# A two-layer diffusion backbone: each layer split into a context pass and a latent pass, with the expert lookups of one beside the mixer of the next

## The chip, the cores and the metric

The kernel runs on one core of one Trainium2 chip, in fp32 throughout. The metric is the device time of one execution in microseconds (us); lower is better. The whole network is one launch.

## The reference

Two layers work on 512 latent tokens and 256 context tokens of width 1024. Per stream and layer:

```
h   = rmsnorm(x) * (1 + sc1) + sh1
y_i = one of four mixers of h @ w_in  (conv with 31 taps, retention, mLSTM, windowed attention)
acc = sum_i sigmoid(gate_i) * (y_i @ w_branch_i)
x   = x + ga1 * (acc @ w_out)
h2  = rmsnorm(x) * (1 + sc2) + sh2
q   = (h2 @ wq), 8 heads x 2 halves;  s = q @ keys.T (128 keys each)
the 16 best of the 16 x 16 sums of both halves' best name 16 of 16384 experts per head
x   = x + ga2 * sum_k softmax_k * gelu(h2 . u[expert_k]) * v[expert_k]      (PEER)
```

Context tokens read only context. Latent tokens read the context through four things: the retention state and the mLSTM state at its end (both directions), and its attention keys and values. In layer 1 the context's own output is not needed, only what the latents read of it. So layer 0 has six blocks of 128 tokens through PEER (2 context, 4 latent) and layer 1 has four.

## The kernel before

Everything runs in stages, and `Engine.stage` makes every engine wait until all engines have ended the stage ahead: mod, then per layer norm, ret (conv and retention), mlstm, attn, merge, out, peerq, route, peer, then final. A stage does context and latents together: a projection (`project`, L502) multiplies each weight column group with 256 context tokens and then with 512 latent tokens. SP streams weights through a ring of four slots of 1 MB. VectorE (DVE) does the conv taps (L989, L993), ScalarE (ACT) the functions, GpSimd (POOL) the gathers.

PEER handles a block of 128 tokens as 128 slots (8 heads of 16 experts). For each slot POOL gathers 128 rows of u (L1993) and of v (L2006), 512 KB each, by an indirect DMA; rings hold 8 u and 6 v tiles. DVE makes the dot product of a u tile with the tokens (L1580), PE sums the v tiles in banks 6 and 7 with four matmuls per slot on four column groups (`v_sum`, L847), one block behind the u's. While DVE does the dots of a block it also searches the next block's experts (`route_part`, L1424 to L1510). The search for a layer's first block stands in the stage peerq: PE projects the first block's queries (part 0), makes its scores (L814), then projects the rest (part 1), and DVE searches meanwhile. X and all scores stay in SBUF. At the end of a block `scaled_sum` (L1562) and `added_sum` (L1570) add the result, with a DMA between that turns its layout.

## Time and profile before

| what | us |
|---|---|
| median of 3 runs (7191.13 to 7218.54) | 7211.33 |
| the profiled execution, its own time | 7216.01 |
| its span, first to last instruction | 7214.1 |
| mod (0 to 155) | 155 |
| layer 0 ahead of PEER (155 to 2076) | 1921 |
| layer 0 PEER, six blocks (2076 to 4251) | 2175 |
| layer 1 ahead of PEER (4251 to 5721) | 1470 |
| layer 1 PEER, four blocks (5721 to 7182) | 1461 |
| final (7182 to 7214) | 32 |

The stretches are read from where the first instruction of a stage's lines starts, and they sum to the span. A stretch outside PEER moves little data and keeps PE busy; a PEER stretch moves data all the time, and PE mostly waits.

### The profile page before, as it was taken

How to read it: one execution, taken by the hardware profiler on the slowest of the kernel's cores; microseconds unless marked ns; L12 is line 12 of the kernel's file. 1: busy time of each engine (PE TensorE's matmuls, PEld its weight loads, DVE VectorE, ACT ScalarE, POOL GpSimd, SP SyncE). 2: the span in 40 equal slices, each digit the busy share in tenths (PEclk: the TensorE clock that was granted, in tenths of full speed). 3: DMA queues.
4: the chain of work that ended last, by engine and by line, in shares of the span. 5: the costliest groups of instructions: out<-in, count | busy, mean ns of one | idle time of the engine just before them, and what ended most of it. 6: DMA issues, size and time to landing. Idle time of an engine off the chain costs nothing. (4 is left out here: it accounts for less than half of the span.)

```text
span 7214.1 us, 59935 instructions
## 1 busy us (share of the span) xinstructions
PE 4410.1 (61%) x21612; PEld 2245.1 (31%) x21612; DVE 3469.4 (48%) x7499; ACT 507.4 (7%) x1090; POOL 2774.3 (38%) x2627
## 2 busy tenths in 40 slices
PE   3868789999940343333344558788999703433446
PEld 1545657655720000000000114465645500000001
DVE  1565545111458656575644215444412586565440
ACT  0101012000110000000000010111200100000000
POOL 0000000000037777777777730000000177777775
PEclk7879885999975555555555559888599855555555
DMA  8101110112248999999999961021022489999998
GB/s 334 35 18 36 62 32 1 59 53 73 82 154 300 371 393 371 386 374 382 367 395 409 392 251 42 30 74 33 9 96 96 154 276 382 388 385 367 405 401 322
DMA packets 564248, 1585.09 MB, mean 220 GB/s; under 512 B 76416, under 2 KB 215680, under 8 KB 563824
## 3 DMA queue, kind: packets, MB, share of 16 engines
q0 software_dynamic: 374032, 1363.67, 49.9%
q1 hardware_dynamic: 189920, 217.59, 9.2%
q8 instruction: 172, 2.82, 0.2%
q14 instruction: 124, 1.02, 0.0%
HBM read 1571.37 MB, written 4.44 MB: 218 GB/s over the span
## 5 line engine op out<-in xcount | busy, mean ns | idle before, releaser
L847 PE MATMUL bank<-arena 128*32 128x256 f32 x10240 | 1367.8, 628 | 1781.1 <-DMA arena<-in_peer_v,arena 1773.4
L1993 POOL DMA_INDIRECT arena<-in_peer_u,arena x1280 | 1387.1, 1084 | 2428.4 <-issue 2333.7
L1580 DVE CUSTOM_DVE_ANT_0 arena<-arena 128x1024 f32<-128x1024 f32 x1280 | 1552.9, 1224 | 1159.6 <-DMA arena<-in_peer_u,arena 1141.4
L2006 POOL DMA_INDIRECT arena<-in_peer_v,arena x1280 | 1352.6, 1057 | 434.8 <-issue 354.1
L847 PEld LDWEIGHTS bank<-arena 128*32 128x32 f32 x10240 | 257.7, 140 | 2882.1 <-DMA arena<-in_peer_v,arena 2864.1
L502 PE MATMUL bank<-arena 128*128 128x512 f32 (+3 forms) x2880 | 937.1, 488 | 9.0 <-ACT arena L1741 4.2
L502 PEld LDWEIGHTS bank<-arena 128*128 128x128 f32 x2880 | 533.9, 193 | 405.7 <-issue 337.1
L767 PE MATMUL bank<-arena 128*128 128x512 f32 (+1 forms) x1536 | 570.4, 525 | 1.7 <-PE bank L732 1.7
L767 PEld LDWEIGHTS bank<-arena 128*128 128x128 f32 x1536 | 294.3, 192 | 261.7 <-issue 245.3
L1930 POOL DMA_DIRECT2D arena<-in_mlstm_gate_b x8 | 4.1, 523 | 821.8 <-DVE arena L1084 821.8
L836 PE MATMUL bank<-arena 128*128 128x128 f32 x20 | 9.1, 453 | 480.6 <-DVE arena L1493 335.0
L1360 DVE TENSOR_TENSOR arena<-bank,arena 128x256 f32<-128x256 f32 (+1 forms) x72 | 43.4, 603 | 535.2 <-PE bank L772 535.2
L772 PE MATMUL bank<-arena 128*128 128x512 f32 (+1 forms) x768 | 290.6, 521 | 0.0
L1888 ACT ACTIVATE arena<-arena 128x16 f32<-128x16 f32 x80 | 17.4, 217 | 3146.4 <-DVE arena L1580 3146.4
L513 PE MATMUL bank<-arena 128*128 128x256 f32 (+1 forms) x960 | 193.0, 364 | 42.9 <-DVE arena L899 42.9
L993 DVE SCALAR_TENSOR_TENSOR arena<-arena 128x512 f32<-128x512 f32 (+1 forms) x360 | 207.0, 656 | 0.0
L513 PEld LDWEIGHTS bank<-arena 128*128 128x128 f32 x960 | 170.7, 194 | 67.7 <-DVE arena L899 43.7
L1562 DVE TENSOR_TENSOR arena<-bank,arena 128x512 f32<-128x512 f32 x20 | 12.9, 686 | 363.6 <-PE bank L847 363.6
L772 PEld LDWEIGHTS bank<-arena 128*128 128x128 f32 x768 | 145.9, 190 | 129.1 <-issue 122.4
L1930 POOL DMA_DIRECT2D arena<-mlstm_rows x24 | 12.8, 536 | 421.4 <-DVE arena L1253 139.0
L836 PEld LDWEIGHTS bank<-arena 128*128 128x128 f32 x20 | 3.6, 179 | 493.1 <-issue 486.3
L725 PEld LDWEIGHTS bank<-arena 128*128 128x128 f32 x640 | 145.8, 333 | 0.0
(264 smaller groups left out, 4326.6 us busy)
## 6 DMA issues: line engine op xcount, KB each, us to landing
arena<-in_w_in SPq DMA_DIRECT2D x74, 1024.0 KB, 5.2
arena<-in_mod_w SPq DMA_DIRECT2D x24, 2048.0 KB, 18.4
arena<-in_peer_wq SPq DMA_DIRECT2D x32, 1024.0 KB, 5.4
arena<-in_peer_u,arena POOLq DMA_INDIRECT x1280
arena<-in_peer_v,arena POOLq DMA_INDIRECT x1280
arena<-mlstm_rows POOLq DMA_DIRECT2D x24, 768.0 KB, 4.5
arena<-in_w_branch SPq DMA_DIRECT2D x32, 512.0 KB, 6.3
arena<-in_w_out SPq DMA_DIRECT2D x8, 1024.0 KB, 6.9
```

Of the source, the lines that this page charges most:

```text
L502: i = mm(b[:, 0:n], w[:, k, m * P:(m + 1) * P], HTk[:, k, t0:t0 + n], start=(k == 0), stop=(k == KD - 1))
L513: i = mm(b[:, 0:n], HTk[:, k, t * P:(t + 1) * P], w[:, k, c0:c0 + n], start=(k == 0), stop=(k == KD - 1))
L725: i = mm(b[:, 0:AD], A["PT"][:, h % 2, x * P:(x + 1) * P], A["V"][:, j, g * AD:(g + 1) * AD], start=(x == 0), stop=(x == len(kb) - 1))
L767: i = mm(b[:, 0:n], wg[:, k, m * P:(m + 1) * P], HTk[:, k, t0:t0 + n], start=(k == 0), stop=(k == KD - 1))
L772: i = mm(b[:, 0:n], wb[:, k, m * P:(m + 1) * P], YSb[:, i_ * BB + k, t0:t0 + n], start=(k == 0), stop=(k == BB - 1))
L847: i = mm(banks[6 + g // 2][32 * j:32 * j + 32, (g % 2) * W:(g % 2 + 1) * W], token_weights(G, n), G["v"][(it * SLOTS + n) % VRING][:, j * ...
L993: v.scalar_tensor_tensor(dst, src, tap, dst, ALU.mult, ALU.add).then_inc(*dv.step())
L1360: v.tensor_tensor(PRD[:, 0:n], b[:, 0:n], g, ALU.mult).then_inc(*dv.step("read", ("branch", l, j, i_, m, t0)))
L1580: v.tensor_tensor_reduce(u, u, G["H2"][:, t * D:(t + 1) * D], 1.0, 0.0, ALU.mult, ALU.add, G["dots"][:, n:n + 1]).then_inc(*dv.step("dot", ...
L1888: act(G["act"][:, hs], G["dots"][:, hs], ACT.Gelu).then_inc(*sc.step("gelu", it, h))
L1993: fl.done(eng.indirect_dma_start(G["u"][x % URING], None, utab, bass.IndirectOffsetOnAxis(G["idxu"][it % 2][:, n:n + 1], 0)), f"u_landed{x ...
L2006: fl.done(eng.indirect_dma_start(G["v"][x % VRING], None, vtab, bass.IndirectOffsetOnAxis(G["idxt"][it % IDX_RING][:, n:n + 1], 0)), f"v_l ...
```

## The change

The program becomes four passes, each through its own mixer: C0 (context, layer 0), L0 (latents, layer 0), C1 (context, layer 1; only states, keys and values) and L1 (latents, layer 1). PEER becomes three calls: PC0 (2 blocks), PL0 (4) and PL1 (4). Every engine's stream is written by generators that yield after each small piece with a written cost. `side_by_side` puts the slots of one call between the pieces of a mixer: PC0 between the pieces of L0, PL0 between those of C1. PL1 follows L1, and L1 follows PL0.

- PC0: 384 slot steps (its 2 blocks, and one more round for the v's of the last) stand in the first 90% of L0's written cost; its rings hold 4 u and 4 v tiles. PL0: 640 slot steps, of which 384 go between the pieces of C1 and the rest behind.
- Mixers work on two of the four heads at a time (`ret0`, `rets0`, `ret1`, ...: 14 to 17 stages per full pass). Retention and mLSTM outputs are made with tokens on the partitions, normed with the DVE's BN statistics and a ScalarE root, and transposed back; the mLSTM rows come by matmuls, not by the DRAM broadcast. BANKS goes from 6 to 5.
- x, h2 and the scores of later blocks go through DRAM; layer 0's context hands its states, keys and values over in DRAM too (ACT issues those DMAs). `added_sum` and its turning DMA are gone.
- In `query`, all 16 query columns are projected first, then come the scores, and the search of the first block's experts stands at its end.

The diff, cut to its core (the generators of TensorE, and of the other engines the parts that are spoken of):

```diff
-BANKS = 6
-URING, VRING = 8, 6
+BANKS = 5
...
+class Pass(NamedTuple):
+    name: str
+    l: int
+    t0: int
+    n: int
+    out: bool
+
+
+C0, L0 = Pass("c0", 0, 0, CTX, True), Pass("l0", 0, CTX, LAT, True)
+C1, L1 = Pass("c1", 1, 0, CTX, False), Pass("l1", 1, CTX, LAT, True)
+PASSES = (C0, L0, C1, L1)
...
+class Call(NamedTuple):
+    name: str
+    l: int
+    first: int
+    blocks: tuple
+
+
+PC0, PL0, PL1 = Call("peer0", 0, 0, (0, 1)), Call("peer1", 0, 2, (2, 3, 4, 5)), Call("peer2", 1, 6, (2, 3, 4, 5))
+CALLS = {"c0": PC0, "l0": PL0, "l1": PL1}
+
+
+def rings_of(call):
+    return (4, 4) if call is PC0 else (8, 6)
...
+def alternate(a, b, each=1):
+
+    live = [a, b]
+    while live:
+        for g in list(live):
+            for _ in range(each if g is b else 1):
+                try:
+                    cost = next(g)
+                except StopIteration:
+                    live.remove(g)
+                    break
+                yield cost
...
+        def side_by_side(win, main, side, steps, share, costs=None):
+
+            each = known[("cost", win)] if known else []
+            total, past, given = sum(each) or 1.0, 0.0, 0
+            for n, cost in enumerate(main):
+                if costs is not None:
+                    costs.append(cost)
+                past += each[n] if each else 0.0
+                while given < min(steps, int(steps * past / (total * share))) if each else False:
+                    next(side)
+                    given += 1
+            for _ in side:
+                pass
...
+            def ret(p, h):
+                mn.stage((f"ret{h}", p.name))
+                R = ret_work(p, h)
+                for tag in ("rk", "rv", "rq"):
+                    if tag == "rv":
+                        for t in range(p.n // P):
+                            yield tokens("rv", p, h, t, 0, W)
+                    elif tag == "rk" or p.out:
+                        for m in range(2):
+                            yield columns(tag, p, h, m)
+                        if p.t0:
+                            for m in range(2):
+                                yield rotate(tag, p, 2 * h + m, "permR", R["raw"][:, m, :])
+                if p.out:
+                    for m in range(2):
+                        yield columns("rg", p, h, m)
+
...
+            def query(p):
+                mn.stage(("query", p.name))
+                pn, (q, _) = p.name, query_work(p)
+                for j in range(HEADS * 256 // W):
+                    for m in range(2):
+                        yield columns("wq", p, j, m)
+                for x, t in enumerate(blocks_of(p)):
+                    for g in range(4):
+                        b = bank(("score", pn, t, g))
+                        for y in range(4):
+                            hc = 4 * g + y
+                            if x == 0:
+                                eng.wait_ge(*at("read", ("wq", pn, hc)))
+                            i = mm(b[:, y * KEYS:(y + 1) * KEYS], q[:, hc, x * P:(x + 1) * P],
                                    KEYT[:, (hc % 2) * KEYS:(hc % 2 + 1) * KEYS], start=True, stop=True)
+                        i.then_inc(*mn.step("full", ("score", pn, t, g)))
+                        yield 1.6
+                call = CALLS[pn]
+                turned(mn, ("idxT", call.first), peer_work(call)["i2"], ("experts", call.first), 0)
+                yield 0.4
...
+            def peer(call):
+                G, nv = peer_work(call), rings_of(call)[1]
+
                 def v_sum(it, n):
+
                     g, m = divmod(n, 32)
                     if n == 0:
                         eng.wait_ge(*at("spread", it))
+                        if it > 0:
                             eng.wait_ge(*at("y_scaled", it - 1))
                     eng.wait_ge(*at("v_landed", it, n))
+                    for j in range(COLS):
+                        i = mm(banks[6 + g // 2][32 * j:32 * j + 32, (g % 2) * W:(g % 2 + 1) * W],
+                               G["ws"][:, g, 32 * m:32 * m + 32], G["v"][((it - call.first) * SLOTS + n) % nv][:, j * W:(j + 1) * W],
+                               start=(m == 0), stop=(m == 31), tile_position=(0, 32 * j))
+                    i.then_inc(*pr.step("v_summed", it, n))
+
+                last = call.first + len(call.blocks) - 1
+                for it in range(call.first, last + 2):
+                    for n in range(SLOTS):
+                        if it > call.first:
                             v_sum(it - 1, n)
+                        if n == (HEADS - 1) * TOPK and it + 1 <= last:
+                            turned(pr, ("idxT", it + 1), G["i2"], ("experts", it + 1), 0)
+                        if n == SLOTS - 1 and it <= last:
+                            turned(pr, ("wT", it), G["w"], ("weighed", it, HEADS - 1), P)
+                        yield 0.5
+                fl.mark(("end", "tensor", call.name), pr.sem)
+
+            def mixer(p):
...
+            def mixer(p):
+                yield from norm(p)
+                if p.out:
+                    yield from conv(p)
+                    yield from alternate(conv_tail(p), ret(p, 0))
+                else:
+                    yield from ret(p, 0)
+                yield from ret_scan(p, 0)
+                yield from ret(p, 1)
+                yield from ret_scan(p, 1)
+                yield from alternate(rows(p), mls(p, 0))
+                yield from mls_scan(p, 0)
+                yield from mls(p, 1)
+                yield from mls_scan(p, 1)
+                yield from attn(p)
+                if p.out:
+                    yield from merge(p)
+                    yield from outp(p)
+                    yield from query(p)
+
+            mod()
+            pr.part("peer0")
+            for _ in mixer(C0):
+                pass
+            costs = []
+            side_by_side("l0", mixer(L0), peer(PC0), 3 * SLOTS, 0.9, costs)
+            fl.marks[("cost", "l0")] = costs
+            pr.part("peer1")
+            costs = []
+            side_by_side("c1", mixer(C1), peer(PL0), 3 * SLOTS, 1.0, costs)
+            fl.marks[("cost", "c1")] = costs
+            pr.part("peer2")
+            for _ in mixer(L1):
+                pass
+            for _ in peer(PL1):
+                pass
+            mn.stage(("final", "final"))
+            mn.finish()
...
+                def route_part(it, h, k):
+
+                    if h == 0 and k == 3:
+                        eng.wait_ge(*at("scores_in", it))
                     if h < HEADS // 2 and k in (3, 11):
+                        top_keys(pr, G, SCO, 2 * h + k // 8)
...
+                def scaled_sum(it):
+
                     eng.wait_ge(*at("v_summed", it, SLOTS - 1))
+                    eng.wait_ge(*at("gap", call.name))
+                    if it > 0:
+                        eng.wait_ge(*at("x_done", it - 1))
+                    for half in range(2):
+                        v.tensor_tensor(YP[:, half * 512:half * 512 + 512].rearrange("p (g c) -> p g c", g=2),
                                         banks[6 + half][:, :].rearrange("p (g c) -> p g c", g=2),
+                                        GAP.unsqueeze(1).to_broadcast([P, 2, W]), ALU.mult)\
+                            .then_inc(*pr.step("y_scaled", it))
+                    eng.wait_ge(*pr.latest())
+                    eng.wait_ge(*at("xs_in", it))
+                    v.tensor_tensor(XS, XS, YP, ALU.add).then_inc(*pr.step("x_done", it))
...
+            def out_rows(p):
+
+                for e in ENG:
+                    eng.wait_ge(*at("end", e, ("merge", p.name)))
+                xs, GA, SC2, SH2, G2, _, _, _ = out_work()
+                s = 0 if p.t0 else 1
+                for x, t in enumerate(blocks_of(p)):
+                    if x == 2:
+                        for dst, part in ((GA, 2), (SC2, 4), (SH2, 3)):
+                            dma(dst, modr[p.l, s:s + 1, part * D:(part + 1) * D].to_broadcast([P, D]), "out_rows")
+                        dma(G2, ins["norm2_g"][p.l:p.l + 1, :].to_broadcast([P, D]), "out_rows", ("out_rows", p.name))
+                    if x >= 2:
+                        eng.wait_ge(*at("h2", p.name, t - 2))
...
+                def x_in(it):
+
+                    t = call.blocks[it - call.first]
+                    if it > 0:
+                        eng.wait_ge(*at("x_stored", it - 1))
+                    for j in range(COLS):
+                        dma(XS[32 * j:32 * j + 32, :].rearrange("p (g c) -> p g c", g=4), quarters(t, j), "xs_in", ("xs_in", it))
+
+                def x_out(it):
+
+                    t = call.blocks[it - call.first]
+                    eng.wait_ge(*at("x_done", it))
+                    for j in range(COLS):
+                        dma(quarters(t, j), XS[32 * j:32 * j + 32, :].rearrange("p (g c) -> p g c", g=4), f"x_stored{t}", ("x_stored", it))
+```

Three places in the order of the instructions. First, PE at the end of layer 0 ahead of its first gathers. Before: L797 is the output projection, L788 and L836 are transposes, L502 the query projection, L814 the scores, L847 `v_sum`.

```order
L797 MATMUL bank<-arena 128x256 x32
L788 MATMUL bank<-arena 128x128 x16
L502 MATMUL bank<-arena 128x256 x128
L814 MATMUL bank<-arena 128x128 x16
L502 MATMUL bank<-arena 128x512 x128
L814 MATMUL bank<-arena 128x128 x80
L836 MATMUL bank<-arena 128x128 x3
```

The same place at the end of C0 in the change (L918 output projection, L910 and L957 transposes, L548 query projection and then L0's conv columns, L942 scores, L602 L0's norm):

```order
L918 MATMUL bank<-arena 128x256 x64
L910 MATMUL bank<-arena 128x128 x16
L548 MATMUL bank<-arena 128x256 x128
L942 MATMUL bank<-arena 128x128 x32
L957 MATMUL bank<-arena 128x128
L602 MATMUL bank<-arena 128x128 x32
L548 MATMUL bank<-arena 128x512 x80
```

The second batch of 128 query matmuls, which stood behind the first scores, is no longer there: only the remaining scores stand between the first block's scores and the transposed expert indices.

Second, PE in L0's merge in the change, where before only L767 (gates) and L772 (branches) stood; L885 and L890 are these two now, L971 is `v_sum` of the context's blocks.

```order
L971 MATMUL bank<-arena 32x256 x8
L885 MATMUL bank<-arena 128x512 x8
L890 MATMUL bank<-arena 128x512 x4
L971 MATMUL bank<-arena 32x256 x12
L885 MATMUL bank<-arena 128x512 x8
L890 MATMUL bank<-arena 128x512 x4
L971 MATMUL bank<-arena 32x256 x16
```

Three or four slots of four matmuls each now stand between every gate and branch pair and the next.

Third, DVE in the conv taps of the latents. Before (L989 first tap, L993 the others, L897 to L901 the rope):

```order
L989 TENSOR_SCALAR arena<-arena 128x512 x2
L993 SCALAR_TENSOR_TENSOR arena<-arena 128x512 x60
L897 TENSOR_TENSOR arena<-arena 128x512
L899 TENSOR_TENSOR arena<-bank,arena 128x512
L901 TENSOR_TENSOR arena<-arena 128x512
```

In the change, in L0 (L1127 and L1131 the taps, L1791 a dot product and the reading of its sum, L1638 to L1651 a piece of the search); 16 taps and two dots stand ahead of these rows:

```order
L1791 ISA arena<-arena 128x1024
L1791 ISA arena 128x1
L1638 TENSOR_TENSOR arena<-arena 128x256
L1641 MAX arena<-arena 128x8
L1644 MATCH_REPLACE arena<-arena 128x256
L1645 MAX_INDEX arena<-arena 128x8
L1648 MAX arena<-arena 128x8
L1651 MAX_INDEX arena<-arena 128x8
L1131 SCALAR_TENSOR_TENSOR arena<-arena 128x512 x16
```

The taps, which were one run of 62, now share DVE with dots and pieces of the search.

## Rows read from the trace of the kernel before

**Rows 1.** The page: busy time, and the granted clock and DMA in 40 slices

```profile
PE 4410.1 (61%) x21612; PEld 2245.1 (31%) x21612; DVE 3469.4 (48%) x7499; ACT 507.4 (7%) x1090; POOL 2774.3 (38%) x2627
...
PEclk7879885999975555555555559888599855555555
DMA  8101110112248999999999961021022489999998
```

**Rows 2.** Windows, layer 0: norm and ret, mlstm, attn, merge, out and peerq

```profile
core 0: us, PE busy (x) PEld busy (x) DVE busy (x) ACT busy (x) POOL busy (x), PEclk, DMA share, GB/s
155.00:627.00 472.00, 348.05 (x1240) 233.14 (x1240) 264.58 (x457) 68.32 (x139) 0.00 (x0) 0.83 0.08 25
627.00:1001.00 374.00, 298.52 (x1296) 228.07 (x1297) 218.95 (x329) 46.80 (x80) 12.28 (x22) 0.86 0.16 51
1001.00:1289.00 288.00, 278.76 (x978) 202.54 (x976) 133.14 (x437) 65.90 (x193) 0.00 (x0) 0.62 0.04 11
1289.00:1789.00 500.00, 498.08 (x1536) 293.54 (x1536) 62.17 (x112) 33.31 (x66) 0.00 (x0) 0.99 0.18 57
1789.00:2076.00 287.00, 278.79 (x1137) 198.93 (x1137) 106.71 (x322) 41.00 (x75) 0.00 (x0) 0.99 0.23 76
```

**Rows 3.** Windows, layer 1: the same five stretches

```profile
4251.00:4653.00 402.00, 277.36 (x904) 169.91 (x904) 195.08 (x303) 57.40 (x110) 0.81 (x1) 0.81 0.14 44
4653.00:4961.00 308.00, 246.52 (x1023) 181.89 (x1024) 169.44 (x268) 37.07 (x56) 12.16 (x22) 0.84 0.20 62
4961.00:5191.00 230.00, 222.97 (x778) 161.34 (x776) 102.61 (x325) 50.55 (x138) 0.00 (x0) 0.63 0.04 14
5191.00:5525.00 334.00, 332.07 (x769) 146.63 (x768) 38.33 (x56) 21.05 (x34) 0.00 (x0) 0.99 0.25 82
5525.00:5721.00 196.00, 188.21 (x929) 146.31 (x929) 91.80 (x295) 29.98 (x59) 0.00 (x0) 0.98 0.35 112
```

**Rows 4.** Windows, PEER: both layers, then a first and a second block

```profile
2076.00:4251.00 2175.00, 825.81 (x6155) 156.61 (x6155) 1246.14 (x2768) 28.66 (x76) 1647.88 (x1536) 0.51 0.98 372
...
5721.00:7182.00 1461.00, 549.45 (x4103) 104.42 (x4103) 809.84 (x1767) 18.46 (x50) 1091.82 (x1024) 0.51 0.98 369
5721.00:5963.00 242.00, 0.45 (x1) 0.18 (x1) 214.11 (x501) 5.89 (x12) 173.09 (x133) 0.50 0.85 282
5963.00:6311.00 348.00, 139.50 (x1027) 26.34 (x1027) 215.72 (x498) 5.02 (x13) 269.63 (x258) 0.50 1.00 387
```

**Rows 5.** Timeline of DVE, start and end of a first block's search

```profile
5623.48 0.49 DVE L1424 MAX8 arena<-arena 128x8 f32<-128x128 f32 x2 [1.23 <-ACT arena L1855]
...
5689.89 0.23 DVE L1495 CAST arena<-arena 128x128 uint32<-128x128 f32 x1
```

**Rows 6.** Source of L993, taps of 512 tokens: ns min/median/max, first and last start

```profile
L993 DVE SCALAR_TENSOR_TENSOR arena<-arena x120: 746/749/752, 4371.4 to 4455.6; 128x512 f32<-128x512 f32 x120
```

**Rows 7.** Lines by form, layer 0 ret: taps of 256 tokens

```profile
L993 DVE SCALAR_TENSOR_TENSOR arena<-arena 128x256 f32<-128x256 f32 x120 | 47.7, 475 | 0.0
```

**Rows 8.** Sources in layer 1: retention states, mLSTM sums and reciprocals

```profile
L593 PE MATMUL bank<-arena x80: 421/421/553, 4547.0 to 4587.1; 128*128 128x128 f32 x80
...
L671 PE MATMUL bank<-arena x64: 275/276/561, 4819.9 to 4911.4; 128*128 128x128 f32 x64
...
L1247 DVE RECIPROCAL arena<-arena x8: 3353/3353/3354, 4827.2 to 4917.9; 128x512 f32<-128x512 f32 x8
```

**Rows 9.** Source of L1580: the dot and the reading of its sum

```profile
L1580 DVE CUSTOM_DVE_ANT_0 arena<-arena x512: 1202/1225/1300, 5726.0 to 6999.6; 128x1024 f32<-128x1024 f32 x171
L1580 DVE DVE_READ_ACCUMULATOR2_ANT arena<- x512: 75/83/89, 5727.1 to 7000.7; 128x1 f32 x171
```

**Rows 10.** Timeline of PE, `v_sum` of one slot (four matmuls, eight records) at either clock

```profile
4102.87 1.08 PE L847 MATMUL bank<-arena 128*32 128x256 f32 x8 [0.16 <-DMA arena<-in_peer_v,arena]
...
4104.15 0.64 PE L847 MATMUL bank<-arena 128*32 128x256 f32 x8 [0.20 <-DMA arena<-in_peer_v,arena]
```

**Rows 11.** Timeline of ACT, a table load between two functions

```profile
4278.09 0.19 ACT L1650 ACTIVATION_READ_ACCUMULATOR arena<-arena 128x1 f32 x1
4278.29 1.28 ACT L1654 ACT_TABLE_LOAD   x1
4279.59 0.20 ACT L1654 ACTIVATE arena<-arena 128x1 f32<-128x1 f32 x1
```

**Rows 12.** DMA issues: weights of w_in, KB each and us to landing

```profile
arena<-in_w_in SPq DMA_DIRECT2D x74, 1024.0 KB, 5.2
```

3199 lines of the change are left out of this document (1760 added, 1439 removed).

## The prediction

> **What bounds the kernel now.** I read the page first: PE is busy 61% of the span, DVE 48%, and neither is the bound throughout, since the slices fall into two kinds [rows 1]. Where the DMA digit is 0 to 2, PE works at granted clocks of mostly 0.7 to 0.9; where it is 9, PE's clock shows 0.5, the lower of its two levels (1.2 GHz). So I made windows by stage. In layer 0 ahead of PEER [rows 2], PE is busy 499 of 500 us in merge, 279 of 288 in attn, 279 of 287 in out and peerq; in norm and ret it is 348 of 472 and in mlstm 299 of 374. What is left there is PE waiting for DVE (taps, rope, norms, scans), one link after the other. Layer 1 is the same, shorter [rows 3]. PEER is a different kernel [rows 4]: a full block takes 348 us at DMA share 1.00 and 387 GB/s, with DVE at 216, PE at 140, POOL at 270. The gathers bound it. A mixer leaves DMA free (share 0.04 to 0.35), PEER leaves PE free: the change lays the one beside the other. What it can give is the DMA time of the blocks moved; what it can cost is PE and DVE time of these blocks in a mixer that is bound by PE and DVE, and the price of splitting the passes.
>
> **What it removes.** In layer 0, PEER's six blocks become four. Layer 1's four take 1461, layer 0's six 2175 [rows 4]: **−714**. The context's two run beside L0.
>
> **C0 alone: 809.** Context and latents no longer share a stage. Layer 1's stretches hold the latents' whole mixer and the context's norm, K, V and states; layer 0's hold the rest of the context too. Their differences, norm and ret 70, mlstm 66, attn 58, merge 166, out and peerq 91 (sum 451), are the floor of what context costs when it fits between the latents' chains [rows 2, 3]. Alone it has chains of its own. Norm and ret: norm 29, conv columns 28, 124 taps of 256 tokens at 0.475 [rows 7] = 59 with 12 of rope and norm beside, projections 39, two halves of scans 30 + 33, boundaries 7: 237. Mlstm, the same way, at half the latents' columns and a third of layer 1's chunks: 158. Attn 69, merge 168 (PE-bound: the difference stands). Out 48, half the query columns 62 and one search 66: 177. Sum 809 (estimates except where a row is named; I give each ±10%).
>
> **L0 and L1 alone: 1476 + 313 and 1476.** Layer 1's stretch is 1470 [rows 3]. The context's K, V and states leave: of 402 some 21, of 230 some 8; of 308 some 29, since eight reciprocals of 3.35 us in the mLSTM scans [rows 8] also give way to per-token work. Merge 334 stands. Out and peerq, 196, become 260: the search. Before, DVE searched from 5623.5 to 5690.1, 66.6 us [rows 5], under the second group of query projections; PE was busy 188 of the 196 us [rows 3]. Now it begins after all scores, and the first gather waits for it: +64. 381 + 279 + 222 + 334 + 260 = **1476**. Ahead of PEER, layer 0 is so 809 + 1476 = 2285 for 1921, +364, and layer 1 +6.
>
> **PC0 beside L0: 313.** PC0 has 256 dots of 1.225 + 0.083 [rows 9] = 335 us of DVE, a second search of 67, and some 7 at the ends, 409; on PE 256 `v_sum`s, each of which shows as eight records and takes 1.08, or 0.64 where the clock is higher [rows 10]; beside a busy mixer I charge 0.64, 164 in all. DVE in L0 alone is near its limit only in the front third and where a scan's chain runs through it; PE is everywhere else. So I charge a step what it needs on the engine that is the limit there. Steps are spread evenly over written cost, one per 2.9 us. Tail beside ret0: taps are 124 × 0.75 [rows 6] = 93 of 125 us, so DVE is full: 42. Retention scans 28, norm, conv columns and ret1 21, rows and mls0 12: front third 103. mLSTM scans and mls1: 58. Attn: DVE is 103 of 230 [rows 3], yet the softmax chain goes DVE, ACT, PE in turn, so dots in front of its links delay PE: 64. Merge and out: 115 steps × 0.64 = 74, and 14 for what a dot delays. 103 + 58 + 64 + 88 = **313**. Bounds: below, the 158 `v_sum`s that fall into PE-bound stretches × 0.64 = 101, if dots hide wholly; above, all 409 + 164 = 573. I take a value near the middle since a mixer stage holds hundreds of short links, and each engine runs its queue in order: a dot whose u tile is late holds the tap or scan behind it, and PE waits for that. The ring of four u tiles covers 4 × 2.7 us of gathers (348 / 128); a transfer queue that waits for SP's 1 MB weights [rows 12] for 5.2 us fits into it.
>
> **C1 beside PL0: 130.** The DMA is the bound here, so C1 costs only what delays gathers. Its start: layer vectors, the gates' chain and norm stand ahead of PL0's first steps, 35; a stage boundary and norm 12; the row chain of mLSTM, which POOL's queue waits for, 35; own DVE work in front of dots 26: 108. The first block, with u alone, has slack of 242 − 214 = 28 [rows 4] to cover it: 80. Traffic: C1's weights 9 MB at 387 GB/s 24, x, h2 and scores through DRAM (2 MB a block) 22, the rest 4. Sum **130**; bounds 20 (traffic hides in the first block, 85% DMA there) and 250. PL1 carries the DRAM trips alone: **25**. Four blocks are 1461 otherwise.
>
> **Function tables: 20.** `ACT_TABLE_LOAD`s go from 62 to 134. One takes 1.28, with 0.02 on each side [rows 11]: 72 × 1.28 = 92 us of ACT, which is busy 7% [rows 1]. Only those in the scans (29) lie between DVE and PE, and half of these show: 20.
> The row shows a function starting 0.02 us after its table. The Trainium skill ("ScalarE: Activation LUTs", What ACT_TABLE_LOAD costs) gives 1.28 for the load and a drain of 1.38 with it, 2.66 a switch. By that, an estimate, the added switches would be 72 × 2.66 = 191 us of ACT and this term about 40; ahead of the load, too, the row has a gap of 0.01 only, so the trace shows no drain and I keep 20.
>
> **The sum.** mod 155 + C0 809 + L0 1476 + side 313 + (PL0 1461 + C1 130) + L1 1476 + PL1 1461 + 25 + final 32 + tables 20 + 2 outside the span = **7360**, against the profiled execution's own 7216 (4.7 above the median of 7211; I leave that). In changes: −714 + 364 + 313 + 130 + 6 + 25 + 20 = +144, **2.0% slower**. No change to a measurement is ±0.5%, 36 us.
>
> **Rivals.**
> (1) *The dots hide (faster).* L0's DVE work is not at its limit outside the taps, and PE runs far enough ahead: the side costs 101, the rest as above: 7360 − 212 = **7148**. It decides at a side cost of 169, below which the change gains, and below 133 it shows. For: DVE is busy 62 of 500 us in merge, 133 of 288 in attn, so two thirds of L0's time has room on DVE. Against: the chains of ret and mlstm.
> (2) *The split passes are cheaper (no change).* Tokens on partitions shorten the scans: norms by BN statistics, no reciprocal of 512 columns, no row broadcasts. If each latent pass is 80 shorter than I sum, **7200**. For: in layer 1 PE idles 125 of 402 and 61 of 308 us [rows 3]. Against: 14 to 17 stage boundaries a pass, each of which empties all engines.
> (3) *The gathers starve (slower still).* POOL's queue is in order and its steps stand in mixer order: `side_by_side` issues a gather only when the mixer's piece ahead has been passed. With C1 at its upper 250 and dots held by late tiles, side 390: 7360 + 120 + 77 = **7557**.
> (4) *The change moves nothing off the bound*: PC0 falls behind L0 and runs after it. That is side = up to 714 at the worst, 7760; the 384 steps all stand within L0, so I give it almost nothing.
>
> **How the numbers follow.** Chances: forecast 0.47, (1) 0.21, (2) 0.14, (3) 0.16, (4) 0.02. Range: from 7110 (rival 1 with C0 40 cheaper) to 7600 (rival 3 and 40), leaving out 2 in 10. The forecast's own range is 7250 to 7470. Faster by over 0.5% (below 7175): (1), and a third of (2): 0.25. Within: most of (2) and forecast's low end: 0.15. Slower: 0.60.
>
> **What would show it.** From the end of mod to L0's first instruction: about 809. L0 about 1790, with DVE above 0.5 busy in its front third and PE in merge near 1.0 at the high clock. PL0 to its end about 1590 at DMA share above 0.9; PL1 1486. Between L1's last score and the first gather of u about 66 us with DMA share near 0. PEER's dots in L0 that wait for DMA would speak for rival 3; an L0 under 1650 for rival 1; a C0 under 730 or L1 under 1400 for rival 2. I am wrong above all if the estimate of the side cost is, since it has the widest bounds.

## The result and the profile after

The changed kernel takes 6966.2 us (median of 8 runs, 6946.2 to 6984.2), the kernel before 7204.1 (8 runs beside them). The ratio is 0.9663, 95% interval 0.9643 to 0.9682: **3.4% faster**. The forecast was 7360 us, 2.0% slower, with a range of 7110 to 7600. It was wrong in sign, and the time lies below the range.

The profiled execution took 6961.2 us, its span is 6959.3. The page of the changed kernel, busy time and the 40 slices:

```profile
PE 4296.9 (62%) x21112; PEld 2190.1 (31%) x21112; DVE 3302.2 (47%) x7990; ACT 660.3 (9%) x1426; POOL 2736.7 (39%) x2582
...
PEclk7779877876799965555555577885999655555555
DMA  8223444588766538999999950110123589999999
```

Shares of busy time are within two points of what they were [rows 1]. What differs is the DMA line: the slices of layer 0's latent mixer, which showed 0 to 2, now mostly show 4 to 8. The windows of the changed kernel follow, in the order C0, then L0 in five stretches (norm and ret, mlstm, attn, merge, out and query), C1 inside PL0, L1 in the same five, PL1:

```profile
155.00:884.00 729.00, 546.87 (x2453) 465.26 (x2453) 267.25 (x845) 124.97 (x288) 0.00 (x0) 0.82 0.31 97
884.00:1279.00 395.00, 239.11 (x721) 137.68 (x720) 326.60 (x755) 59.67 (x122) 107.45 (x92) 0.78 0.49 162
1279.00:1597.00 318.00, 230.87 (x1058) 136.98 (x1058) 197.48 (x502) 73.93 (x145) 137.81 (x129) 0.80 0.71 243
1597.00:1867.00 270.00, 256.18 (x1298) 157.76 (x1290) 181.75 (x466) 63.08 (x155) 142.89 (x142) 0.67 0.82 285
1867.00:2273.00 406.00, 396.27 (x1689) 170.89 (x1689) 56.23 (x87) 23.57 (x37) 121.43 (x127) 0.99 0.66 227
2273.00:2549.00 276.00, 208.03 (x892) 122.16 (x889) 94.57 (x294) 24.68 (x43) 24.90 (x26) 0.87 0.42 147
2549.00:4090.00 1541.00, 651.98 (x4548) 203.24 (x4547) 844.92 (x1883) 49.40 (x113) 1109.36 (x1024) 0.55 0.96 363
4090.00:4419.00 329.00, 229.82 (x720) 130.34 (x720) 162.49 (x338) 53.28 (x113) 0.00 (x0) 0.83 0.13 42
4419.00:4671.00 252.00, 186.67 (x705) 120.58 (x706) 100.66 (x327) 64.44 (x132) 0.00 (x0) 0.83 0.15 40
4671.00:4895.00 224.00, 217.57 (x730) 155.54 (x729) 100.63 (x319) 51.52 (x142) 0.00 (x0) 0.61 0.04 11
4895.00:5229.00 334.00, 331.87 (x769) 146.72 (x769) 38.72 (x56) 20.71 (x34) 0.00 (x0) 0.99 0.23 73
5229.00:5478.00 249.00, 187.74 (x673) 116.89 (x673) 92.05 (x291) 24.67 (x43) 0.00 (x0) 0.88 0.26 91
5478.00:6939.00 1461.00, 545.89 (x4103) 104.07 (x4103) 809.97 (x1769) 18.42 (x46) 1083.52 (x1024) 0.51 0.98 374
```

Against [rows 2 to 4]: layer 0 ahead of the latents' PEER went from 1921 to 729 + 1665 = 2394 (+473), its PEER from 2175 to 1541 with C1 inside (−634), layer 1's mixer from 1470 to 1388 (−82), its PEER stayed at 1461, and the final went from 32 to 20 (−12). That is −255, the difference of the two spans.

One boundary is not the same in both traces. Before, layer 1's stretch begins at 4251, where the last sums of PEER end; the norm's first instruction comes at 4265.4, behind `added_sum`. In the change, L1 begins at 4090 with its norm's first instruction, 7 us after the last sums.

Read two pairs. The first pair is L1 alone against [rows 3]. Norm and ret went from 402 to 329 us, with DVE busy 195 to 162 and PE 277 to 230. Mlstm went from 308 to 252, with DVE 169 to 101 and PE 247 to 187. Attn went from 230 to 224, and merge stayed at 334. Out and query went from 196 to 249, since the search now stands bare. The second pair is L0 against L1: the same mixer, with PC0 beside it, is 277 us longer.

### The profile page after: what moved, and what is told of

It reads as the page before. It is cut to its first block and busy times, and to the rows that moved or that the text cites. A ratio compares the mean times of both kernels' runs of the same rounds, so it can differ in the third digit from the quotient of the medians.

```text
span 6959.3 us, 59943 instructions
## 1 busy us (share of the span) xinstructions
PE 4296.9 (62%) x21112; PEld 2190.1 (31%) x21112; DVE 3302.2 (47%) x7990; ACT 660.3 (9%) x1426; POOL 2736.7 (39%) x2582
## 2 busy tenths in 40 slices
DMA  8223444588766538999999950110123589999999
## 5 line engine op out<-in xcount | busy, mean ns | idle before, releaser
L2467 POOL DMA_INDIRECT arena<-in_peer_u,arena x1280 | 1398.2, 1092 | 3305.1 <-DVE arena L1702 1578.2
L971 PE MATMUL bank<-arena 128*32 128x256 f32 x10240 | 1236.6, 581 | 1372.7 <-DMA arena<-in_peer_v,arena 1367.1
L1791 DVE CUSTOM_DVE_ANT_0 arena<-arena 128x1024 f32<-128x1024 f32 x1280 | 1541.9, 1223 | 916.7 <-DMA arena<-in_peer_u,arena 903.2
L2480 POOL DMA_INDIRECT arena<-in_peer_v,arena x1280 | 1329.2, 1038 | 758.7 <-PE bank L971 382.8
L548 PE MATMUL bank<-arena 128*128 128x512 f32 (+1 forms) x2624 | 979.5, 535 | 158.0 <-issue 62.0
L971 PEld LDWEIGHTS bank<-arena 128*32 128x32 f32 x10240 | 261.4, 134 | 2307.8 <-DMA arena<-in_peer_v,arena 2212.3
L548 PEld LDWEIGHTS bank<-arena 128*128 128x128 f32 x2624 | 519.8, 200 | 603.4 <-issue 573.5
L885 PE MATMUL bank<-arena 128*128 128x512 f32 (+1 forms) x1536 | 577.2, 529 | 1.7 <-PE bank L847 0.9
L885 PEld LDWEIGHTS bank<-arena 128*128 128x128 f32 x1536 | 292.8, 192 | 262.7 <-issue 244.3
L1561 DVE TENSOR_TENSOR arena<-bank,arena 128x512 f32<-128x512 f32 (+1 forms) x72 | 43.4, 603 | 581.4 <-PE bank L890 562.8
L890 PE MATMUL bank<-arena 128*128 128x512 f32 (+1 forms) x768 | 290.6, 521 | 0.0
L957 PE MATMUL bank<-arena 128*128 128x128 f32 x20 | 9.1, 455 | 443.6 <-DVE arena L1685 336.4
L559 PE MATMUL bank<-arena 128*128 128x256 f32 (+1 forms) x960 | 209.7, 379 | 4.4 <-DVE arena L1039 4.4
L1131 DVE SCALAR_TENSOR_TENSOR arena<-arena 128x512 f32<-128x512 f32 (+1 forms) x360 | 210.2, 658 | 2.1 <-DVE arena L1131 0.4
L559 PEld LDWEIGHTS bank<-arena 128*128 128x128 f32 x960 | 177.9, 203 | 37.8 <-issue 15.4
L890 PEld LDWEIGHTS bank<-arena 128*128 128x128 f32 x768 | 145.9, 190 | 129.0 <-issue 122.4
L918 PE MATMUL bank<-arena 128*128 128x256 f32 x640 | 146.1, 387 | 6.8 <-DVE arena L1586 3.9
L1714 DVE COPY arena<-bank 128x512 f32<-128x512 f32 (+1 forms) x24 | 14.5, 603 | 279.5 <-PE bank L548 279.5
L957 PEld LDWEIGHTS bank<-arena 128*128 128x128 f32 x20 | 3.6, 180 | 453.8 <-DVE arena L1685 337.3
L840 PEld LDWEIGHTS bank<-arena 128*128 128x128 f32 x640 | 137.8, 316 | 0.4 <-DVE arena L1530 0.4
## 6 DMA issues: line engine op xcount, KB each, us to landing
arena<-in_w_in SPq DMA_DIRECT2D x120, 1024.0 KB, 5.3
arena<-in_peer_wq SPq DMA_DIRECT2D x24, 1024.0 KB, 5.5
arena<-in_w_out SPq DMA_DIRECT2D x12, 1024.0 KB, 6.9
score_rows<-arena ACTq DMA_DIRECT2D x7, 1024.0 KB, 3.9
```

Of the source, the lines that this page charges most:

```text
L548: i = mm(b[:, 0:p.n], w[:, k, m * P:(m + 1) * P], HTk(p)[:, k, :], start=(k == 0), stop=(k == KD - 1))
L559: i = mm(b[:, 0:n], HTk(p)[:, k, t * P:(t + 1) * P], w[:, k, c0:c0 + n], start=(k == 0), stop=(k == KD - 1))
L840: i = mm(b[:, 0:AD], A["PT"][:, h % 2, x * P:(x + 1) * P], A["V"][:, j, g * AD:(g + 1) * AD], start=(x == 0), stop=(x == len(kb) - 1))
L885: i = mm(b[:, 0:p.n], wg[:, k, m * P:(m + 1) * P], HTk(p)[:, k, :], start=(k == 0), stop=(k == KD - 1))
L890: i = mm(b[:, 0:p.n], wb[:, k, m * P:(m + 1) * P], YS(p, i_)[:, k, :], start=(k == 0), stop=(k == BB - 1))
L918: i = mm(b[:, 0:W], acc[:, k, x * P:(x + 1) * P], w[:, k, :], start=(k == 0), stop=(k == KD - 1))
```

## The experiments

**1 and 2. Nothing side by side, and PC0 alone taken out.** Both run the call before the mixer it had stood beside:

```diff
             total, past, given = sum(each) or 1.0, 0.0, 0
+            if not steps:
+                for _ in side:
+                    pass
...
-            side_by_side("l0", mixer(L0), peer(PC0), 3 * SLOTS, 0.9)
+            side_by_side("l0", mixer(L0), peer(PC0), 0, 0.9)
...
-            side_by_side("c1", mixer(C1), peer(PL0), 3 * SLOTS, 1.0)
+            side_by_side("c1", mixer(C1), peer(PL0), 0, 1.0)
```

> PC0 runs whole before L0, and PL0 whole before C1; nothing stands side by side, the work is the same. In the trace of the changed kernel L0 beside PC0 took 1665 us, L1 alone 1388, PL0 with C1 inside 1541, PL1 alone 1448. Theory A (a latent pass alone costs 1388, so the side work in L0 cost 277): PC0 alone is a first block 242, a full one 352 and a last 180, 774 in all; L0 1388; C1 alone about 250, PL0 1448. That makes 6961 + 497 + 157 = 7615 us. Theory B (L0 alone costs what the forecast gave, 1476, and the side work is cheaper, 189): 88 more, 7703 us.

> Only PC0 is taken out of L0 and runs before it; C1 stays inside PL0. Theory A: 6961 + 1388 + 774 - 1665 = 7458 us. Theory B: 7546 us. If the stretches add up, this run and the one with both in series differ by what C1 costs alone less what it costs inside PL0, 157 us by theory A.

Measured: 7636 us (two runs, ratio 1.0579, 1.0541 to 1.0617) with both taken apart, 7555 us (1.0473, 1.0445 to 1.0501) with PC0 alone. The windows of the first run show PC0, L0 in its five stretches, then PL0 and C1:

```profile
884.00:1747.00 863.00, 277.21 (x2051) 52.46 (x2051) 381.39 (x768) 7.13 (x21) 526.40 (x511) 0.50 0.88 316
1749.00:2079.00 330.00, 229.33 (x720) 129.96 (x720) 162.56 (x338) 53.05 (x113) 0.00 (x0) 0.84 0.13 41
2079.00:2330.00 251.00, 185.88 (x705) 120.27 (x706) 100.63 (x327) 64.43 (x132) 0.00 (x0) 0.83 0.15 40
2330.00:2554.00 224.00, 217.69 (x730) 155.67 (x730) 100.50 (x319) 51.39 (x142) 0.00 (x0) 0.61 0.04 11
2554.00:2888.00 334.00, 331.79 (x768) 146.63 (x768) 38.72 (x56) 20.82 (x34) 0.00 (x0) 0.99 0.23 73
2888.00:3137.00 249.00, 187.76 (x673) 117.00 (x673) 91.89 (x291) 24.67 (x43) 0.00 (x0) 0.88 0.31 108
...
3137.00:4602.00 1465.00, 548.15 (x4103) 104.12 (x4103) 813.89 (x1776) 18.43 (x46) 1084.41 (x1024) 0.51 0.98 374
4602.00:4762.00 160.00, 97.98 (x444) 82.54 (x444) 35.29 (x108) 30.63 (x66) 0.00 (x0) 0.81 0.25 78
```

L0 alone takes 1388 us, as L1 does. So theory B falls: the pass was mis-sized, and the side cost is 1665 − 1388 = 277, near its forecast of 313. By stretch, beside less alone: front third 65, mlstm 67, attn 46, merge and out 99; forecast 103, 58, 64, 88. C1 costs 160 alone and 1541 − 1465 = 76 inside PL0. Theory A's totals rest on parts that I had put wrong: PC0 alone took 863 us in the first run and 868 in the second, not 774, and C1 alone took 160, not 250. In the first run the two errors cancel, so that its total of 7615 came close by luck; in the second only PC0's shows.

**3. The rings of four.** PC0 stands whole before L0 again, with the rings of the other calls. The added tiles lie where a mixer has its own, so PC0's gathers now also wait until all engines have ended C0's query:

```diff
-    return (4, 4) if call is PC0 else (8, 6)
+    return (8, 6)
...
-                if call is not PC0:
-                    for e in ENG:
-                        eng.wait_ge(*at("end", e, ("query", "l0" if call is PL0 else "l1")))
+                for e in ENG:
+                    eng.wait_ge(*at("end", e, ("query", "c0" if call is PC0 else "l0" if call is PL0 else "l1")))
```

> PC0 runs whole before L0, as in the run that took 7555 us, but with 8 u and 6 v tiles for its rings, as the other two calls have. There, with rings of four, PC0 alone took 868 us against 774 worked out from the blocks of the kernel before (242 + 352 + 180). Theory (the rings of four cost those 94): 7461 us. Rival (the rest of PC0 costs it, its start or the sum at its end): no change, 7555 us.

Measured: 7446 us (ratio 1.0328, 1.0307 to 1.0348). PC0 took 759 us:

```profile
884.00:1643.00 759.00, 270.46 (x2051) 51.92 (x2051) 377.45 (x772) 8.42 (x22) 535.06 (x512) 0.52 0.96 360
```

The rings of four cost 104 us when PC0 stands alone (DMA share 0.88 against 0.96). Beside L0 PC0 costs 277 us. Alone it costs 863 with the same rings, or 759 with rings for which the mixer leaves no room.

**4. Dots cut short.** PC0's dot products leave out seven eighths of the columns:

```diff
-v.tensor_tensor_reduce(u, u, G["h2"][it % 2], ...
+c = 128 if call is PC0 else D
+v.tensor_tensor_reduce(u[:, 0:c], u[:, 0:c], G["h2"][it % 2][:, 0:c], ...
```

> PC0's dot products take 128 of 1024 columns (work is left out: the context's expert weights are then of a part of the row); gathers, reads and order stay. DVE loses about 256 x 1.0 = 260 us beside L0. Theory A, side cost is paid on the engine that is the limit of the stage, so DVE's part of the 277 is what L0 lost outside merge: 66 in the front third, 63 in mLSTM, 36 in attention, of which three quarters go: about -120, 6840 us. Rival: the cost is the handing over between pieces and PE's sums, so dots are nearly free: -30 or less, 6930 us.

Measured: 6899 us (ratio 0.9569, 0.9528 to 0.9610), −67: between theory and rival. Its four runs spread over 54 us, so the 67 is good to some 30. The windows from L0's start:

```profile
884.00:1245.00 361.00, 232.06 (x720) 133.51 (x720) 244.54 (x752) 59.57 (x122) 91.42 (x92) 0.81 0.54 177
1245.00:1552.00 307.00, 224.09 (x1059) 130.86 (x1059) 120.91 (x501) 74.08 (x145) 121.96 (x129) 0.82 0.74 252
1552.00:1803.00 251.00, 234.62 (x1290) 143.92 (x1290) 115.78 (x465) 63.04 (x155) 133.08 (x141) 0.75 0.86 304
1803.00:2206.00 403.00, 394.94 (x1689) 170.63 (x1689) 44.20 (x87) 23.57 (x37) 116.14 (x124) 0.99 0.66 229
```

DVE loses 237 us over these four, and they get 34, 11, 19 and 3 us shorter. Merge hides the dots. The front third, with the taps, doesn't, and even there half of the 65 stays.

**5. `v_sum` twice.** The context's sums come out nearly doubled:

```diff
-                    for j in range(COLS):
+                    for j in [*range(COLS)] * (2 if call is PC0 and 0 < m < 31 else 1):
```

> PC0's four matmuls per slot are issued twice, except in each group's first and last slot (so the context's expert sums are nearly doubled): 240 x 0.64 = 154 us more of PE beside L0. The short dots took only 67 off the 277 of side cost; what is left, 210, is then PE's sums, 164, and about 46 of handing over. Theory (PE pays for every sum in full, wherever it stands): +154, 7120 us. Rival (only in merge, out and query, where PE is busy all the time, about 130 of the 256 sums): +80, 7046 us. Rival (the second matmul group hides in the wait for the gathers): under +30.

Measured: 6982.5 us, ratio 0.9665 (0.9648 to 0.9683), against 0.9663 of the changed kernel. By the ratios that can't be told from zero, within some 19 us; the profiled execution, the slowest of the four, is 32 us above the changed kernel's. The last rival named the size but not the reason. Attn, then merge:

```profile
1604.00:1852.00 248.00, 226.86 (x1826) 136.50 (x1818) 179.02 (x465) 63.17 (x155) 142.70 (x141) 0.91 0.87 309
1852.00:2297.00 445.00, 439.54 (x2537) 198.23 (x2541) 56.38 (x87) 23.57 (x37) 119.47 (x126) 0.99 0.60 207
```

Merge is 39 us longer, so PE does pay for sums there, but attn is 22 us shorter, at a granted clock of 0.91 where it had 0.67. Also, sums that stand together are cheaper than I had read from [rows 10]. PE of the changed kernel in merge, three slots between a branch and a gate:

```profile
2096.47 3.60 PE L890 MATMUL bank<-arena 128*128 128x512 f32 x8
2099.99 1.50 PE L971 MATMUL bank<-arena 128*32 128x256 f32 x24
2101.43 2.84 PE L885 MATMUL bank<-arena 128*128 128x512 f32 x6
```

Three slots take 1.50 us, 0.50 each, and PE stands idle neither before nor behind them. So a sum in merge costs 0.5, and no price of the burst itself shows.

**6. PC0 later.** The steps begin at 34% of L0's written cost and still end at 90%, so they also stand closer:

```diff
-int(steps * past / (total * share))
+int(steps * (past - first * total) / (total * (share - first)))    # first=0.34
```

> PC0's 384 steps start only after the first third of L0's written cost (behind retention) and still end at nine tenths, so they stand closer. Theory (cost is paid where the engine is at its limit; the front third, bound by DVE, costs 66 of the 277): these 66 go, and 20 come back from the denser rest: about 6920 us. Rival (the gathers through rings of four can't keep the denser pace: alone PC0 took 868 us, and the window is now 780 of mixer): tiles are late, the mixer's own work stands behind them: 7000 us or more.

Measured: 7318 us (ratio 1.0132, 1.0116 to 1.0148), 352 us slower than the changed kernel. The rival had said 7000 or more, and held. Merge:

```profile
1855.00:2617.00 762.00, 504.57 (x2208) 204.64 (x2211) 156.27 (x262) 40.26 (x55) 288.55 (x275) 0.79 0.64 224
```

It takes 762 us where it had 406, at a DMA share of 0.64, so the rate of the DMA is not what holds it. One burst of it, PE, then DVE, then POOL:

```profile
2206.98 1.93 PE L971 MATMUL bank<-arena 128*32 128x256 f32 x32
2218.51 1.08 PE L971 MATMUL bank<-arena 128*32 128x256 f32 x8 [9.60 <-DMA arena<-in_peer_v,arena]
```

```profile
2207.14 0.69 DVE L1561 TENSOR_TENSOR arena<-bank,arena 128x512 f32<-128x512 f32 x1 [13.61 <-issue]
...
2208.48 1.22 DVE L1791 CUSTOM_DVE_ANT_0 arena<-arena 128x1024 f32<-128x1024 f32 x1
```

```profile
2210.51 1.14 POOL L2467 DMA_INDIRECT arena<-in_peer_u,arena  x1 [11.22 <-DVE arena L1791]
2211.95 1.99 POOL L2480 DMA_INDIRECT arena<-in_peer_v,arena  x1 [0.30 <-issue]
```

Four slots are summed at once from the ring, the fifth waits 9.6 us. Its tile could be fetched only after POOL's u gather ahead of it, which waited 11.2 us for a dot, which stood behind the mixer's own instruction on DVE (L1561), which by the program waits for the branch's matmuls. The changed kernel has three or four slots in a burst and a ring of four.

**7. PC0 later, in finer pieces.** The late start again, but merge hands over after each gate and after each branch:

```diff
                             i.then_inc(*mn.step("full", ("gate", pn, j, i_, m)))
+                            yield p.n / 512 * 6.9
...
-                            yield p.n / 512 * 10.4
+                            yield p.n / 512 * 3.5
```

> The late start again (7318 us, with merge at 767 us and PE idle for 244 before the sums of v tiles), but a merge piece now ends after each gate and after each branch, so that at most four slots stand together instead of five or six. Theory (the fifth slot of a burst finds no tile, since rings hold four, and a gather comes only after the dots behind the mixer's own instruction): the stall goes, merge about 450, in all about 7000 us. Rival (the rate is the limit: POOL issues a u and a v in 2.5 us and the steps of a 10.4 us piece need 13): merge stays over 650, 7200 us or more.

Measured: 7110.5 us (ratio 0.9853, 0.9833 to 0.9873), 208 below the late start and between theory and rival. Merge takes 569 us:

```profile
1848.00:2417.00 569.00, 481.33 (x2225) 189.97 (x2225) 157.33 (x262) 40.26 (x55) 294.30 (x279) 0.91 0.85 302
```

With the same work, rings and start, merge is 193 us shorter, of the 356 by which the late start had made it longer. So the length of the bursts against the ring is more than half of that. At a DMA share of 0.85 the other 163 may be the pace; what they are stays open.

**8. Turns in the scans.** DVE waits for PE's products of the chunk before:

```diff
-                        if u >= 2:
-                            eng.wait_ge(*at("full", ("rS", pn, h, u - 2)))
+                        if u >= 1:
+                            eng.wait_ge(*at("full", ("rS", pn, h, u - 1)))
```

(In the retention outputs it waits for `rB` of the chunk before, where it waited for `rA` of the one before that, and in the mLSTM scan for `mAB`, where it had no such wait.)

> In the retention and mLSTM scans DVE begins a chunk only when PE has ended its products of the chunk before, as in the kernel before, where DVE and PE took turns (4.44 us a chunk and direction). Work is the same. Theory (the latent pass came out 88 us shorter than forecast, since PE runs ahead of DVE in the scans, which I had priced at the old pace): the scans lose most of what they had won, about +40 for mLSTM and +20 for retention in each latent pass and half in C0: +130, 7096 us. Rival (the new scans are short because DVE has less to do, per-token columns and BN statistics; taking turns or not doesn't matter): under +40.

Measured: 6998 us (ratio 0.9694, 0.9678 to 0.9710), +32, or +22 by the ratios. My theory of +130 fell: how far PE runs ahead is not what made the passes short. L1's norm and ret took 339 us where they had 329, its mlstm 252 as before. The edit does not bring back the old order of retention, in which each state waited for the product of its own round.

**9. More DVE work in the mLSTM scan.** The masking is done five times:

```diff
+                            for _ in range(5):
-                            v.scalar_tensor_tensor(h2(es), h2(es), 1.0, mask, ALU.min, ALU.mult).then_inc(*mn.step())
-                            eng.wait_ge(*mn.latest())
+                                v.scalar_tensor_tensor(h2(es), h2(es), 1.0, mask, ALU.min, ALU.mult).then_inc(*mn.step())
+                                eng.wait_ge(*mn.latest())
```

> In the mLSTM scans DVE repeats the masking of each chunk's weights four times more (0.46 us each, the result is the same): 4 x 0.46 x 16 = 30 us of DVE in each latent pass, 15 in C0. Taking turns had cost only some 22 us in all, so running ahead is not what makes the new scans short. Theory (DVE's own work on a chunk is what paces the scan, and it fell: 169 us busy in mLSTM of layer 1 before, 99 now): it shows in full, +75, 7041 us. Rival (the scan is paced by round trips over ACT and PE, DVE has slack between): under +25.

Measured: 7029 us (ratio 0.9741, 0.9716 to 0.9766), +62. L1's mlstm:

```profile
4463.00:4738.00 275.00, 196.42 (x705) 126.49 (x705) 126.64 (x390) 64.43 (x132) 0.00 (x0) 0.80 0.14 37
```

DVE is busy 26 us more and the stretch is 23 us longer, so nearly all of it shows. DVE's instructions are links of the chain that paces the scan. That DVE's work alone is the pace does not follow: without the added work DVE is busy 32 of the 50 us of L1's first mLSTM scan, and a chain over PE and ACT that goes through DVE would lengthen in the same way.

**10 to 12. Versions that could be better.** First comes the search under the query projections: the scores of a group of heads are made as soon as its four columns are there, and DVE searches them while PE projects on.

```diff
+                        if j % 2 == 0 and j:
+                            yield from score(0, blocks_of(p)[0], j // 2 - 1)
...
+                    if c in (7, 11, 15):
+                        found(blocks_of(p)[0], (c - 7) // 4)
+                        yield 0
```

> In query, the scores of the first block's heads are made as soon as their four query columns are there, and DVE searches them while PE projects on: three of four groups of top keys (10.7 us each of the 61 that follow C0's last score) hide under projections, in C0, L0 and L1. What stays is the last group and the picking, 28 us. Theory: 3 x 32 = -95, 6871 us. Rival (DVE's copies of the query columns stand behind the searches in its queue, banks fill up, PE waits): less than -40.

Measured: **6901 us** (ratio 0.9566, 0.9548 to 0.9583), −65, two thirds of the theory's 95: by the windows 24 in C0, 23 in L0's and 23 in L1's query. PE's wait at the end of L1's query, the changed kernel's row, then this one's:

```profile
L957 PE MATMUL bank<-arena 128*128 128x128 f32 x1 | 0.5, 476 | 53.6 <-DVE arena L1685 53.6
```

```profile
L966 PE MATMUL bank<-arena 128*128 128x128 f32 x1 | 0.5, 477 | 30.2 <-DVE arena L1694 30.2
```

Then, on top of it, the finer merge pieces of 7 and PC0's steps from 15% on (first=0.15):

> An attempt at a better version: the search under the query projections (6901 us), merge in the finer pieces, and PC0's steps from 15% of L0's written cost on, one per 2.4 instead of 2.9. Theory (the front third costs 66 us since dots and taps share DVE; a sixth of it is relieved, bursts stay within the ring): -15 against the run with the search alone, 6886 us. Rival (every burst costs PE a gap of 0.76, and 32 more of them stand in merge, and the pace is too near the ring's limit): +25, 6926 us.

Measured: 6933.5 us (ratio 0.9609, 0.9592 to 0.9627), 32 slower than the search alone, as the rival had it. Its merge took 433 us. The run changes two things at once, the pieces and the start, so which of them costs the 32 stays open. In both comparisons, this one and experiment 6, the earlier start is the faster.

Last, the search version with filler for PE in L1's attention, which came from experiment 5:

```diff
+                    if p is L1:
+                        for j in [*range(COLS)] * 4:
+                            i = mm(banks[6][32 * j:32 * j + 32, 0:W], ident[:, 0:32], A["K"][:, 0:W], start=True, stop=True,
+                                   tile_position=(0, 32 * j))
+                        i.then_inc(*mn.step())
                     yield 4.7 if p.t0 else 2.4
```

> The search under the query projections (6901 us), and in L1's attention 16 short matmuls (four slots' worth of v_sum, on a bank nobody reads then) after each of its 34 steps, work that nothing needs. Where PC0's sums stood twice in L0, attention took 248 us at a granted clock of 0.91, against 270 at 0.67 with the sums once; L1's attention alone takes 225 at 0.61 with PE busy 218 of them. Theory (attention runs on PE at the lower clock level, and more PE work there raises the granted clock by more than it costs): PE's own 218 become about 140 and the added work 34 x 2 = 68, so about 208, -17: 6884 us. Rival (the clock was up for another reason, or the softmax chain over DVE and ACT sets the pace): the added work costs 34 x 2 to 4 us, +70 or more, 6971 us.

Measured: **6881 us** (ratio 0.9530, 0.9511 to 0.9550), the fastest kernel of this study, 1.2% below the change. L1's attention:

```profile
4618.00:4831.00 213.00, 205.38 (x1819) 129.88 (x1820) 98.03 (x320) 51.87 (x142) 0.00 (x0) 0.98 0.04 12
```

The clock is 0.98 where it was 0.61, and PE is busy 205 us where the search version had 218, in spite of the added work. The stage takes 213 us where it took 225, so 12 of the 20 between the medians are its own; the rest is within what the two intervals leave open.

## Why the prediction was wrong

The forecast's terms against the profile of the changed kernel:

| term | forecast | measured | off |
|---|---|---|---|
| C0 alone | 809 | 729 | −80 |
| L0 alone (from experiment 1) | 1476 | 1388 | −88 |
| PC0 beside L0 | 313 | 277 | −36 |
| PL0 with C1 inside | 1591 | 1541 | −50 |
| L1 alone | 1476 | 1388 | −88 |
| PL1 | 1486 | 1461 | −25 |
| tables, final | 52 | 20 | −32 |

With mod 155 and 2 outside the span on both sides: 7360 − 399 = 6961.

**The step that failed is "C0 alone" and "L0 and L1 alone"**: 256 of the 399, and enough alone to turn the sign (7360 − 256 = 7104 against 7216). By stretch, forecast and measured, in C0 and then in a latent pass:

| stretch | C0 | L0 or L1 |
|---|---|---|
| norm and ret | 237, 178 | 381, 329 |
| mlstm | 158, 145 | 279, 252 |
| attn | 69, 71 | 222, 224 |
| merge | 168, 170 | 334, 334 |
| out and query | 177, 165 | 260, 249 |

So 163 of the 256 lie in norm and ret, 67 in mlstm, 34 in out and query. For the latent passes I had taken layer 1's old stretches and subtracted what leaves them: 21 us of context in norm and ret, and 29 in mlstm, of which the reciprocals were 27. To see what really left, I divide both traces at the same places. Before, the head with the norm, the retention scans, the mLSTM scans:

```profile
4251.00:4309.00 58.00, 11.79 (x49) 9.59 (x50) 17.97 (x51) 23.17 (x51) 0.00 (x0) 0.50 0.26 82
...
4534.00:4617.00 83.00, 42.66 (x234) 38.87 (x232) 40.69 (x55) 4.90 (x6) 0.00 (x0) 0.67 0.00 0
...
4776.00:4923.00 147.00, 88.96 (x525) 86.39 (x524) 91.00 (x129) 5.04 (x8) 6.41 (x12) 0.68 0.21 72
```

In L1 of the change, the norm, then the two halves of the retention scans and of the mLSTM scans:

```profile
4090.00:4106.00 16.00, 6.87 (x33) 5.85 (x34) 9.57 (x28) 12.09 (x29) 0.00 (x0) 0.61 0.29 98
...
4293.00:4330.00 37.00, 18.82 (x105) 17.42 (x106) 22.19 (x80) 10.90 (x28) 0.00 (x0) 0.72 0.12 36
...
4391.00:4419.00 28.00, 15.15 (x104) 13.57 (x104) 18.94 (x68) 6.84 (x19) 0.00 (x0) 0.86 0.15 48
...
4512.00:4562.00 50.00, 29.54 (x174) 25.14 (x174) 31.98 (x121) 22.96 (x52) 0.00 (x0) 0.76 0.09 27
...
4619.00:4671.00 52.00, 32.03 (x173) 27.63 (x174) 32.25 (x121) 22.62 (x52) 0.00 (x0) 0.70 0.09 26
```

The head fell from 58 to 16. Before, it held `added_sum`, which waits 11.4 us for its DMA, then the chain of the gates, then the squares of all six blocks ahead of the first root; the first transpose came 30.6 us after PE's last work. Two of the six blocks, 4.9 us each, were the context's. The other 32 of these 42 us my sum left in.

The retention scans fell from 83 to 37 + 28 = 65. Before, a round went DVE, PE, DVE in turn and took 4.44 us for the four heads:

```profile
4549.85 0.69 DVE L1041 TENSOR_TENSOR arena<-arena 128x512 f32<-128x512 f32 x1
...
4552.85 0.69 DVE L1053 TENSOR_TENSOR arena<-arena 128x512 f32<-128x512 f32 x1 [2.30 <-PE bank L593]
4553.57 0.69 DVE L1056 TENSOR_TENSOR arena<-arena,bank 128x512 f32<-128x512 f32 x1
4554.30 0.69 DVE L1041 TENSOR_TENSOR arena<-arena 128x512 f32<-128x512 f32 x1
```

In the change the products of all chunks are made first, and the recurrence of two heads in both directions is one run on DVE, 3.86 us for each half. It looks much shorter, but of the ten old rounds four were the context's (two chunks in two directions), and these 4 × 4.44 = 18 us are the whole difference. The new form of the scans saved the latents nothing that these rows show.

The mLSTM scans fell from 147 to 50 + 52 = 102. The context's four rounds end at 4805.4, so 29 of these 45 us are the context's, and 16 are what the latents gained; 27 us of reciprocals on DVE had stood there.

The projections fell by 13 in norm and ret and by 11 in mlstm. The context's matmuls there had kept PE busy for some 29 and 32 us, but part of that came back as waiting: behind the conv's taps PE idles 45.6 us at a stretch where it had 25.8, and for the gates' rows in mlstm there is a new wait of 22.2 us for ACT.

So in L1 the context's leaving gave some 41 us in norm and ret and 40 in mlstm, where my sum had 21 and 2. With the 32 of the head and the 16 of the mLSTM scans that makes the 129 by which the two stretches fell, for 50 in the sum. For C0, where each item was an estimate, the two halves of the retention scans took 38 us for 63 and the norm 14 for 29.

This is read from the two traces. Of the runs, experiment 8 shows that taking turns is worth little, and experiment 9 that DVE's work on a chunk of mLSTM shows in full; none takes the context or the head out by itself.

**Point by point.** The removed two blocks (−714) were there to be removed: alone, PC0 with full rings takes 759. The side cost was 277 for 313, the term on which I had hung the most doubt, and whose error I had called the likeliest. Its total came out nearer than its parts. In merge it was right in kind: 72 us, with PE busy 396 for 332, which is close to 115 sums at 0.5. Elsewhere dots shortened by seven eighths give back 64 of the 205, and doubled sums lengthen merge above all (experiment 5). What the other 140 or so are, waits at the handing over, bursts, or PE at the lower clock, stays open. The exposed search was right: 53.6 and 60.6 us of PE idle after L1's and C0's last score, and −65 when part of it is hidden. C1 inside PL0 cost 76 for 130. PL1's 25 for trips through DRAM did not show: 1461 for 1461, at 390 GB/s in its full blocks. The end of the kernel gave 12: before, DVE idled 11.4 us there for `added_sum`'s DMA, which is gone, and for which the sum took nothing off. The working also has two slips that change nothing: PE is busy 498 of the 500 us in merge, not 499, and C0's out and query add up to 176, not 177.

**Rival 2** named the failing term (80 a pass) but stopped at 7200, since it left C0 and the rest as they were; its chance was 0.14. Both signs that I had set for it came, a C0 under 730 (729) and an L1 under 1400 (1388). Its reason, shorter scans by tokens on the partitions, holds for at most the 16 us in mLSTM. **Rival 1** gave the direction but not the reason: it had the side cost at 101. **Rival 3** was wrong for the change, and right one step beside it: the late start is just that starvation. I had written that a ring of four covers 4 × 2.7 us of gathers. Experiment 7 shows that the number of slots in a burst counts as well: at the same pace, halving the pieces gave back 193 us in merge.

The tables: 134 loads of 1.28 us, 172 us of ACT for 80 before; their cost is inside the measured passes. At L1's first scan a load from 4293.84 ends at 4295.12, and the function starts at 4295.14, so the added 92 us stand without a further gap. The Trainium skill ("ScalarE: Activation LUTs", What ACT_TABLE_LOAD costs) would put a drain of 1.38 beside each; here, as before, the trace shows none.

## What to carry to other kernels

When a part of the work leaves a stage, find its rounds, blocks and matmuls in the old trace and price each, with the head of the stage and the waits that take their place; an old stage less a round figure is a price only for what kept its instructions. When two programs are laid side by side, compare the longest burst with the ring that feeds it before comparing rates: with steps that stand closer, bursts of five or six slots on a ring of four cost 352 us, and halving the pieces gave back 208 of them. And run the halves apart once, since that alone separates what a split costs from what the overlap gives.

## What was not expected of the hardware

The granted clock of attention varied with what stood beside it. It was 0.61 alone, 0.67 with PC0's sums and dots, 0.75 with the dots cut short, 0.91 with the sums twice, and 0.98 with filler. Merge is at 0.99 where PE is busy throughout, alone, in the change and with the sums twice, and at 0.79 and 0.91 in the two late starts, where PE waits. Filler that nothing reads made the stage shorter by 12 us and the kernel by 20: at 0.61 the busy share of PE (0.97) hid that its matmuls ran at the lower of the two levels (1.2 GHz) much of the time.
